# A hybrid attention, retention and MLP block on 8 cores: own-token projections as plain fp32 matmuls on unsplit weights, with more weight buffers

## Chip, cores and metric

The kernel runs on the 8 cores of one Trainium2 chip. Each core computes 64 of the 512 tokens from start to end, without talking to the others, so each streams all weights. The metric is the device time of the slowest core in microseconds.

## The reference

One layer over 512 tokens with 16 meta tokens ahead, width 1024, everything in fp32:

```python
a = _rmsnorm(h, norm_mix_pre)
proj = a @ w_in                              # 1024 x 7680
q_a, k_a, v_a, q_r, k_r, v_r, g_r, gate_a, gate_r = split(proj)
o_a = _window_attention_with_sinks(q_a, k_a, v_a, attn_sinks)   # 16 heads of 64, 4 kv heads, window 128, meta keys
o_r = _retention(q_r, k_r, v_r, g_r)                            # 4 heads of 256, rotary, decay, silu gate
mixed = sigmoid(gate_a) * o_a + sigmoid(gate_r) * o_r
h = h + _rmsnorm(mixed @ w_out, norm_mix_post)
f = _rmsnorm(h, norm_ffn_pre)
f = square(relu(f @ w_up)) @ w_down          # 1024 x 4096, 4096 x 1024
h = h + _rmsnorm(f, norm_ffn_post)
```

## The kernel before

**Steps and slots.** The weights lie in HBM as 66 slots of 1 MB, each of two *steps*. A step is 128 x 1024 fp32 numbers. The list `STEPS` (line 52) sets the order of all the work. A K step is one 128-column tile of the retention keys for all 528 context columns. Every other step is two contraction tiles (128 rows each) of 512 output columns. The order is K 0 (2 steps), qr 0 (4), K 1 (2), kv (4), K 2 (2), qr 1 (4), K 3 (2), then qa, g (two groups of 4 steps each), ga 0, gr 0, v 0, v 1, ga 1, gr 1 (4 each), wo (8), up (8 groups of 4), dn (2 groups of 16): 132 steps. 8 are K, 4 are kv; the other 120 project the core's own 64 tokens only.

**Hi and lo.** To keep fp32's precision with fp32r matmuls, which read a rounded form, weights and activations are split. ACT copies a step to `w_hi` as fp32r (line 514), DVE subtracts it from the raw weights into `w_lo` (line 733); POOL does the subtraction for a part of the steps (line 411), and DVE the copy for a few (line 731). For the own steps the stationary operand is 128 columns wide: 64 of the tokens' high halves and 64 of their low halves. PE multiplies them with the high halves of the weights and then with the low halves, four matmuls of 512 columns a step (line 1232, v steps line 1214 with 256 columns). PSUM then holds two sums in partitions 0 to 63 and 64 to 127.

**Fold.** When a group is done, ACT evacuates its PSUM bank to `evac` (lines 555 and 558), and `fold` on PE (line 1041) multiplies each 128 x 128 piece by `fold64`, two identities on top of one another: this adds the two halves and turns the result so that features lie on partitions. Four plain fp32 matmuls a group, 24 groups. `LAG` sets by how many steps evacuation and fold come later.

**Rest of PE.** Retention scores (`ret_scores`, line 1100, plain fp32), attention scores (line 1066, plain fp32), retention rows (`ret_rows`, lines 1118 to 1120, fp32r; here the scores are multiplied with the context rows, and v projects the result `pa`), turned probabilities (lines 1073 and 1074), attention values (lines 1084 and 1086, plain fp32), head sums and norm sums (lines 1129 and 1137), and `spread_rms` (line 1145), which brings a token's scale onto all partitions. They are hung behind steps by hand, in `aux`.

**Queues.** Each engine walks the same list of steps. `steps_ahead` says how far ACT, DVE and POOL split ahead of PE (ring `w_hi` of 5, later 9 places). The SP queue loads the slots in order; each waits until PE has done with the slot that had its place (`step_done`): 6 places at first, one more from slot `KEYS_FREE_SLOT` on, 7 more from `ROWS_FREE_SLOT` on, when earlier buffers are dead. ACT, DVE and POOL take no instruction out of order, so a wait holds all that stands behind it.

**Joints.** Between wo and up two norms stand in a chain over PE, DVE, POOL and ACT (`h_and_f`): squares, sums on PE, mean square (line 871), power on POOL (line 473), diagonal (line 878), spread on PE, scaling, and then the splitting of `fx` (lines 672 and 953). After dn follows one such norm and the store.

Of the kernel before, what the change touches and what calls it, by code (L numbers as in the profile page):

```python
# [20 lines left out]
F32 = mybir.dt.float32  # L21
# [6 lines left out]
P = 128  # L28
D = 1024
# [16 lines left out]
RAW = 6  # L46
RING = 5
RAW_MORE, RING_MORE = 7, 4
# [30 lines left out]
LAG = {g: int(g[0] not in ("v", "wo") and g not in (("qr", 1), ("ga", 1), ("gr", 1), ("dn", 1))) for g in GROUPS}  # L79

POOL_STEPS = [AT[step] for step in (("g", 0, 2), ("g", 1, 2), ("ga", 0, 2), ("gr", 0, 2), ("v", 0, 2), ("v", 1, 2), ("gr", 1, 0), ("wo", 0, 0), ("wo", 0, 2))]
POOL_STEPS += list(range(AT["up", 0, 2], AT["dn", 0, 0], 4)) + list(range(AT["dn", 0, 2], N_STEPS, 3))

DVE_HI_STEPS = list(range(AT["dn", 0, 4], N_STEPS - 4, 9))
# [15 lines left out]
KEYS_FREE_SLOT, ROWS_FREE_SLOT = AT["g", 0, 2] // 2 + 1, AT["ga", 1, 0] // 2  # L100
SLOT_PLACE, SLOT_TENANT = places(N_STEPS // 2, RAW, {KEYS_FREE_SLOT: 1, ROWS_FREE_SLOT: RAW_MORE})
STEP_PLACE, STEP_TENANT = places(N_STEPS, RING, {AT["wo", 0, 0]: RING_MORE})
# [5 lines left out]
def hybrid_block(nc, x_rows, meta_rows, w_cols, sinks, weights, consts, cos_sin_in, decay_in, mask_in, out):  # L108
    ctx = ExitStack()
    with ctx:  # L110
# [10 lines left out]
        w_hi = keep("w_hi", [P, RING, STEP], F32R)  # L121
# [24 lines left out]
        pa = m_buf("pa", [P, KT, RH, 2 * Q], F32R)  # L146
        xo = m_buf("xo", [P, KT, 2 * Q], F32R)
# [5 lines left out]
        qrot = m_buf("qrot", [P, KT, Q])  # L153
        krot = m_buf("krot", [P, KT, CTX])
# [3 lines left out]
        sink = m_buf("sink", [P, 2, 8])  # L158
        r_hi = m_buf("r_hi", [P, len(TILES), D], F32R)
# [13 lines left out]
        k_part = e_buf("k_part", [P, 4, CTX])  # L173
# [8 lines left out]

        p32 = l_buf("p32", [P, 2, RH * Q])
# [8 lines left out]
        th_a = l_buf("th_a", [P, KT, Q])  # L192
        o_a = l_buf("o_a", [P, KT, Q])
        o_r = l_buf("o_r", [P, KT, Q])
        mx = l_buf("mx", [P, KT, 2 * Q], F32R)
        with ExitStack() as arriving:
            raw_tail = arriving.enter_context(nc.sbuf_tensor("raw_tail", [P, 2, STEP], F32))
        w_lo_tail = l_buf("w_lo_tail", [P, 2, STEP], F32R)
# [3 lines left out]

        ut = keep("ut", [P, UT, 2 * Q], F32R)
        fx = keep("fx", [P, KT, 2 * Q], F32R)
        h = keep("h", [P, KT, Q])
        wy = keep("wy", [P, KT, Q])
        f32_in = keep("f32_in", [P, KT, Q])
        relu = keep("relu", [P, 2, 4 * Q])
        relu2 = keep("relu2", [P, 2, 4 * Q])

        with ExitStack() as arriving:
            raw_more = arriving.enter_context(nc.sbuf_tensor("raw_more", [P, RAW_MORE, 2, STEP], F32))
        w_lo_more = keep("w_lo_more", [P, RAW_MORE, 2, STEP], F32R)
        w_hi_more = keep("w_hi_more", [P, RING_MORE, STEP], F32R)


        ps = ctx.enter_context(nc.psum_tensor("ps", [P, 8, COLS], F32))

        raw_landed = [sem(f"raw_landed{i}") for i in range(RAW + 1 + RAW_MORE)]
        first_landed, hi_ready, hi_dve_ready, step_done = sem("first_landed"), sem("hi_ready"), sem("hi_dve_ready"), sem("step_done")  # L220
        lo_ready, lo_pool_ready = sem("lo_ready"), sem("lo_pool_ready")
# [10 lines left out]
        q_parts, qrot_ready, k_parts, krot_ready = sem("q_parts"), sem("qrot_ready"), sem("k_parts"), sem("krot_ready")  # L232
# [6 lines left out]
        r_hi_ready, r_lo_ready, pa_done, pa_hi_ready, pa_lo_ready = (sem(n) for n in ("r_hi_ready", "r_lo_ready", "pa_done", "pa_hi_ready", "pa_lo_ready"))  # L239
# [3 lines left out]
        or_gated, or_scaled, mixed, mx_hi_ready, mx_ready = (sem(n) for n in ("or_gated", "or_scaled", "mixed", "mx_hi_ready", "mx_ready"))  # L243
        nsq_ready = sem("nsq_ready")
        wy_ready, wy_scaled, h_ready, hw_ready, f_ready, fx_hi_ready, fx_ready = (
            sem(n) for n in ("wy_ready", "wy_scaled", "h_ready", "hw_ready", "f_ready", "fx_hi_ready", "fx_ready"))
        relu_ready, sq_full, u_hi_ready, u_ready = sem("relu_ready"), sem("sq_full"), sem("u_hi_ready"), sem("u_ready")
# [5 lines left out]
        def raw_slot(n):  # L253
            place = SLOT_PLACE[n]
            return raw[:, place] if place < RAW else raw_tail[:] if place == RAW else raw_more[:, place - RAW - 1]
# [5 lines left out]
        def lo_of(s):  # L261

            place = SLOT_PLACE[s // 2]
            slot = w_lo[:, place] if place < RAW else w_lo_tail[:] if place == RAW else w_lo_more[:, place - RAW - 1]
            return slot[:, s % 2, :]

        def hi_of(s):

            place = STEP_PLACE[s]
            return w_hi[:, place, :] if place < RING else w_hi_more[:, place - RING, :]  # L270

        def hi_signal(s):

            count = sum(1 for e in DVE_HI_STEPS if e <= s)
            return (hi_dve_ready, count) if s in DVE_HI_STEPS else (hi_ready, s + 1 - count)
# [6 lines left out]
        def lo_signal(s):  # L282

            count = sum(1 for e in POOL_STEPS if e <= s)
            return (lo_pool_ready, count) if s in POOL_STEPS else (lo_ready, s + 1 - count)

        def steps_ahead(s):

            wide = RING_MORE - (s - AT["up", 0, 0]) // 8 if s >= AT["up", 0, 0] else 0
            return min(s + RING - 1 + max(wide, 0), N_STEPS - 1)  # L290
# [107 lines left out]
        def _(pool):  # L398
# [5 lines left out]
            added, split_steps = [0], [0]  # L404

            def split_until(last):

                while split_steps[0] < len(POOL_STEPS) and POOL_STEPS[split_steps[0]] <= AT[last]:
                    s = POOL_STEPS[split_steps[0]]
                    pool.wait_ge(*hi_signal(s))  # L410
                    nc.gpsimd.tensor_tensor(lo_of(s), raw_of(s), f32(hi_of(s)), ALU.subtract).then_inc(lo_pool_ready, 1)  # L411
                    split_steps[0] += 1
# [23 lines left out]
            def rotate_k(hd):  # L436
                def do():
                    pool.wait_ge(k_parts, hd + 1)
                    if hd == 0:
                        pool.wait_ge(xw_lo_ready, 3)  # L440
                    nc.gpsimd.tensor_tensor(krot[:, 2 * hd, :], k_part[:, 0], k_part[:, 2], ALU.subtract)
                    nc.gpsimd.tensor_tensor(krot[:, 2 * hd + 1, :], k_part[:, 1], k_part[:, 3], ALU.add).then_inc(krot_ready, 1)
# [6 lines left out]
            def relu_squared(idx):  # L449
                def do():  # L450
                    pool.wait_ge(relu_ready, idx + 1)
                    if idx >= 2:
                        pool.wait_ge(u_ready, idx - 1)
                    nc.gpsimd.tensor_tensor(relu2[:, idx % 2, :], relu[:, idx % 2, :], relu[:, idx % 2, :], ALU.mult).then_inc(sq_full, 1)  # L454
                return do

            def own_columns():
# [3 lines left out]
                pool.wait_ge(recent_lo_ready, 1)  # L461
                nc.gpsimd.tensor_copy(xo[:, :, 0:Q], xw_hi[:, :, OWN])
                nc.gpsimd.tensor_copy(xo[:, :, Q:], xw_lo[:, :, OWN]).then_inc(xo_ready, 1)
# [26 lines left out]
            split_until(("ga", 0, 2))  # L490
            scale_probs()
            split_until(("v", 1, 2))
            power(0, 2)()
            split_until(("gr", 1, 0))
            power(1, 2)()
            split_until(("up", 0, 2))
            power(2, 1)()
            power(3, 1)()
            split_until(("up", 1, 2))
            for idx in range(8):  # L500
                relu_squared(idx)()
                split_until(STEPS[AT["up", 0, 2] + 4 * (idx + 3)])
            split_until(STEPS[-1])
# [4 lines left out]
        def _(act):  # L508
            def split(s):
                if s == 1 or s % 2 == 0 or s - 1 in DVE_HI_STEPS:  # L510
                    act.wait_ge(*arrival(s))
# [854 lines left out]
```

## Time and profile before

| what | value |
|---|---|
| median of 3 runs | 327.9 us (327.64 to 331.62) |
| span of the profiled execution, slowest core | 321.4 us |
| spans of the 8 cores | 317.7 to 321.4 us |
| PE, DVE, ACT, POOL busy | 82%, 74%, 57%, 43% |
| moved by DMA | 73.40 MB |
| granted TensorE clock, core 0 | 0.912 of 2.4 GHz |

The span runs from the first to the last instruction; the device time has a little more around it. PE's busy time includes the pipeline's latency, so pieces of PE work are best measured from one start to the next. A plain fp32 matmul stands in the profile as two records.

### The profile page before, as it was taken

The page shows a single profiled execution, that of the slowest core. Times are in us where ns is not written, and L with a number is a line of the kernel's source. Part 1 is how long each engine was busy: PE and PEld are TensorE (multiplying, and loading weights), DVE is VectorE, ACT ScalarE, POOL GpSimd, SP SyncE. Part 2 cuts the span into 40 slices and gives each one's busy share as a digit, 9 for nine tenths or more (in the row PEclk, how much of TensorE's full clock was granted, in tenths as well). Part 3 has the DMA queues.
Part 4 walks back from the last instruction along what each step waited for, and adds up shares of the span by engine and source line. Part 5 has one row for each costly group of instructions (what it writes and reads, how often), then busy time and mean ns, then how long its engine had stood idle before and what let it go on. Part 6 is the DMA issues. An engine that isn't in the chain of part 4 may idle for free.

```text
span 321.4 us, 4855 instructions; the slowest of 8 cores (317.7 to 321.4 us)
## 1 busy us (share of the span) xinstructions
PE 264.2 (82%) x1498; PEld 219.5 (68%) x1498; DVE 239.3 (74%) x231; ACT 181.9 (57%) x251; POOL 137.0 (43%) x83
## 2 busy tenths in 40 slices
PE   2779999999987999989998954399887767596882
PEld 1779996999965999976776743278754535384661
DVE  1594998559399483357488987598999999968922
ACT  0578964524293557259695954478874773429100
POOL 0403983955162211503222712307966687409400
PEclk9979999999997999899997997579999996879596
DMA  6999945519139997139999999969999997000001
GB/s 181 281 371 330 312 157 189 206 34 318 42 130 264 299 371 244 33 143 285 330 334 350 348 335 353 344 224 330 322 332 336 342 355 273 0 1 2 0 0 34
DMA packets 11432, 73.40 MB, mean 228 GB/s; under 512 B 1536, under 2 KB 2048, under 8 KB 3088
## 3 DMA queue, kind: packets, MB, share of 16 engines
q1 hardware_dynamic: 11408, 73.10, 68.2%
q8 instruction: 13, 0.21, 0.3%
q14 instruction: 11, 0.09, 0.1%
HBM read 72.83 MB, written 0.26 MB: 227 GB/s over the span
## 4 chain that ended last, share of the span: by engine, by line
PE 57%; DVE 21%; issue 9%; ACT 5%; DMA 4%; SPq 1%; POOL 1%; DVEq 1%; POOLq 0%; ACTq 0%
PE ps L1232 21%; PE ps L1186 15%; DVE w_lo_more L733 7%; DVE w_lo L733 6%; PE ps L1041 4%; DMA raw<-in_weights 4%; PE ps L1100 3%; DVE ut L958 2%; ACT w_hi L514 2%; PE ps L1118 2%; PE ps L1120 2%; PE ps L1119 2%; DVE diag L878 2%; DVE w_hi L731 1%; PE ps L1199 1%
## 5 line engine op out<-in xcount | busy, mean ns | idle before, releaser
L733 DVE TENSOR_TENSOR w_lo<-raw,w_hi 128x1024 fp32r<-128x1024 f32 x56 | 89.1, 1624 | 26.4 <-ACT w_hi L514 26.2
L514 ACT ACTIVATE w_hi<-raw 128x1024 fp32r<-128x1024 f32 x61 | 62.7, 1054 | 45.6 <-PE ps L1186 21.0
L733 DVE TENSOR_TENSOR w_lo_more<-raw_more,w_hi 128x1024 fp32r<-128x1024 f32 x21 | 33.2, 1619 | 4.2 <-ACT w_hi L514 4.1
L411 POOL TENSOR_TENSOR w_lo<-raw,w_hi 128x1024 fp32r<-128x1024 f32 x7 | 18.3, 2609 | 30.0 <-ACT w_hi L514 30.0
L514 ACT ACTIVATE w_hi<-raw_more 128x1024 fp32r<-128x1024 f32 x26 | 26.3, 1051 | 6.8 <-PE ps L1232 6.8
L1041 PEld LDWEIGHTS ps<-const,evac 128*128 128x128 f32 x192 | 24.9, 194 | 6.1 <-issue 4.6
L1232 PE MATMUL ps<-w_hi,xo 128*128 128x512 f32 x80 | 27.6, 427 | 0.0
L1041 PE MATMUL ps<-const,evac 128*128 128x64 f32 x192 | 24.8, 273 | 2.8 <-ACT evac L555 1.4
L411 POOL TENSOR_TENSOR w_lo_more<-raw_more,w_hi 128x1024 fp32r<-128x1024 f32 x6 | 18.0, 2996 | 13.3 <-ACT w_hi L514 13.3
L555 ACT ACTIVATE evac<-ps 128x512 f32<-128x512 f32 x14 | 8.4, 598 | 25.8 <-PE ps L1232 25.1
L1232 PE MATMUL ps<-w_lo,xo 128*128 128x512 f32 x60 | 19.6, 408 | 3.5 <-DVE w_lo L733 3.5
L411 POOL TENSOR_TENSOR w_lo<-raw,w_hi_more 128x1024 fp32r<-128x1024 f32 x6 | 17.0, 2845 | 8.8 <-ACT w_hi_more L514 8.8
L1186 PE MATMUL ps<-xw_hi,w_hi 128*128 128x264 f32 x128 | 18.3, 296 | 2.3 <-DVE krot L746 1.9
L1186 PEld LDWEIGHTS ps<-xw_hi,w_hi 128*128 128x128 f32 x128 | 17.3, 197 | 3.6 <-issue 3.3
L782 DVE TENSOR_TENSOR k_part<-ps,cos_sin 128x528 f32<-128x528 f32 x16 | 10.2, 699 | 11.2 <-PE ps L1186 11.2
L473 POOL TENSOR_TENSOR rms<-rms,neg_half 64x1 f32<-64x1 f32 (+1 forms) x5 | 3.1, 612 | 35.6 <-DVE rms L871 35.6
L514 ACT ACTIVATE w_hi_more<-raw 128x1024 fp32r<-128x1024 f32 x17 | 17.5, 1052 | 0.8 <-PE ps L1232 0.8
L733 DVE TENSOR_TENSOR w_lo<-raw,w_hi_more 128x1024 fp32r<-128x1024 f32 x11 | 17.6, 1619 | 0.4 <-ACT w_hi_more L514 0.4
L514 ACT ACTIVATE w_hi_more<-raw_more 128x1024 fp32r<-128x1024 f32 x15 | 15.0, 1049 | 4.8 <-PE ps L1232 4.8
L1232 PE MATMUL ps<-w_lo,ut 128*128 128x512 f32 x28 | 12.0, 518 | 6.9 <-DVE w_lo L733 6.9
L1186 PE MATMUL ps<-xw_lo,w_hi 128*128 128x264 f32 x128 | 17.5, 291 | 0.0
L454 POOL TENSOR_TENSOR relu<-relu 128x256 f32<-128x256 f32 x8 | 10.3, 1291 | 16.6 <-ACT relu L679 12.6
(187 smaller groups left out, 639.1 us busy)
## 6 DMA issues: line engine op xcount, KB each, us to landing
raw<-in_weights SPq DMA_DIRECT2D x39, 1024.0 KB, 11.8
raw_more<-in_weights SPq DMA_DIRECT2D x21, 1024.0 KB, 17.6
raw_tail<-in_weights SPq DMA_DIRECT2D x5, 1024.0 KB, 9.8
rows<-in_x_rows SPq DMA_DIRECT2D x4, 512.0 KB, 7.0
raw<-in_weights SPq DMA_DIRECT2D x2, 512.0 KB, 11.9
decay<-in_decay SPq DMA_DIRECT2D x1, 640.0 KB, 23.7
cos_sin<-in_cos_sin SPq DMA_DIRECT2D x1, 528.0 KB, 12.6
out<-wy SPq DMA_DIRECT2D x2, 128.0 KB, 1.8
```

Source lines behind the costliest of these rows:

```text
L411: nc.gpsimd.tensor_tensor(lo_of(s), raw_of(s), f32(hi_of(s)), ALU.subtract).then_inc(lo_pool_ready, 1)
L454: nc.gpsimd.tensor_tensor(relu2[:, idx % 2, :], relu[:, idx % 2, :], relu[:, idx % 2, :], ALU.mult).then_inc(sq_full, 1)
L514: nc.scalar.activation(hi_of(s), raw_of(s), ACT.Copy).then_inc(hi_ready, 1)
L555: nc.scalar.activation(evac[:, j % 2, :], bank(g), ACT.Copy).then_inc(evac_done, 1)
L733: nc.vector.tensor_tensor(lo_of(s), raw_of(s), f32(hi_of(s)), ALU.subtract).then_inc(lo_ready, 1)
L782: last = nc.vector.tensor_tensor(k_part[:, n].rearrange("p (a c) -> p a c", a=2), key_ps[e], cos_sin[:, tab].rearrange("p (a c) -> p a c", ...
L878: nc.vector.tensor_tensor(diag[:, 0:n, :], ident[0:Q, 0:Q].unsqueeze(1).to_broadcast([Q, n, Q]), rms[:, RMS[c]].unsqueeze(2).to_broadcast( ...
L958: nc.vector.tensor_copy(quad(ut, idx)[:, :, 0:Q], relu2[:, idx % 2, :].rearrange("p (m q) -> p m q", m=4)).then_inc(u_hi_ready, 1)
L1041: last = mm(dst[:, m, :], evac[:, FOLDS.index(g) % 2, m * P:(m + 1) * P], fold64, start=True, stop=True)
L1100: last = mm(score_bank(t)[0:r, hd * Q:hd * Q + Q], krot[:, 2 * hd + e, c0:c0 + r], qrot[:, 2 * hd + e, :], start=e == 0, stop=e == 1)
L1186: last = mm(key_ps[part][:, n, :], w[:, k * P:(k + 1) * P], x[:, k, n * HALF:(n + 1) * HALF], start=n_pass == 0 and k == 0, stop=n_pass == ...
L1232: last = mm(bank(g), x[:, k, :], w[:, kk * COLS:(kk + 1) * COLS], start=w is hi and k == 0, stop=w is lo and k == k_last)
```

## The change

The own steps read the raw fp32 weights and 64-column fp32 activations, two plain fp32 matmuls a step instead of four fp32r ones. Both contraction tiles add into the same 64 columns, so PSUM holds one sum in partitions 0 to 63; the fold reads 64 rows and only turns. Splitting is left for the K and kv steps, with a ring of two high halves. `pa`, `mx`, `fx` and `ut` are plain fp32, without the instructions that split them; half of `pa` is taken by DVE instead of ACT, and the squares of up move from POOL to DVE. The factor 0.5 of `mx` goes into the epsilon of its norm. The products of the rotary keys go in part straight to `krot`. Evacuations come at once behind a group's last step, folds 1 or 2 steps behind. The weights get 8 places at first, then 2 more each from slots 18, 27 and 32 on, and 4 more from slot 45 on.

```diff
-RAW = 6
-RING = 5
-RAW_MORE, RING_MORE = 7, 4
+RAW = 8
+HI = 2
...
-LAG = {g: int(g[0] not in ("v", "wo") and g not in (("qr", 1), ("ga", 1), ("gr", 1), ("dn", 1))) for g in GROUPS}
...
+FOLD_LAG = {g: 1 if g[0] in ("v", "wo") or g in (("qr", 1), ("ga", 1), ("gr", 1)) else 2 for g in GROUPS}
+
+SPLITS = [s for s, step in enumerate(STEPS) if step[0] in ("K", "kv")]
...
+KEYS_FREE, SCORES_FREE, ROWS_FREE, MIXER_FREE = 18, 27, 32, 45
...
+SLOT_PLACE, SLOT_TENANT = places(N_STEPS // 2, RAW, {KEYS_FREE: 2, SCORES_FREE: 2, ROWS_FREE: 2, MIXER_FREE: LATE})
...
+        def splits_ahead(s):
+
+            return min(sum(1 for e in SPLITS if e <= s) + HI - 1, len(SPLITS))
...
-                if slot == KEYS_FREE_SLOT:
+                if slot == KEYS_FREE:
                     sp.wait_ge(step_done, AT["K", 3, 1] + 1)
-                    sp.wait_ge(krot_ready, RH)
-                    sp.wait_ge(qrot_ready, 2)
-                if slot == ROWS_FREE_SLOT:
-
-                    sp.wait_ge(pa_done, len(TILES))
-                    sp.wait_ge(sink_exp, 1)
+                if slot == SCORES_FREE:
+                    sp.wait_ge(sc_done, len(TILES))
+                if slot == ROWS_FREE:
+                    sp.wait_ge(pa_done, len(TILES) + 3)
+                if slot == MIXER_FREE:
+                    sp.wait_ge(mx_ready, 2)
...
+            evacuations = {LAST[g]: g for g in GROUPS}
             for s, step in enumerate(STEPS):
                 g = evacuations.get(s)
 
-                at_once = g is not None and (LAG[g] or g in (("wo", 1), ("dn", 1)))
-                if at_once:
+                if g is not None:
                     evacuate(g, LAST[g])
-                split_until(steps_ahead(s))
-                if g is not None and not at_once:
-                    evacuate(g, LAST[g])
+                split_until(splits_ahead(s))
...
-                        last = mm(dst[:, m, :], evac[:, FOLDS.index(g) % 2, m * P:(m + 1) * P], fold64, start=True, stop=True)
+                        last = mm(dst[:, m, :], evac[0:Q, FOLDS.index(g) % 2, m * P:(m + 1) * P], fold64[0:Q], start=True, stop=True)
...
-                pe.wait_ge(*hi_signal(s))
+                if split:
+                    pe.wait_ge(hi_ready, split_count(s))
+                elif s % 2 == 0:
+                    pe.wait_ge(*arrival(s))
...
-                    for w in (hi, lo):
-                        if w is lo:
-                            wait_lo()
-                        for kk in range(2):
-                            k = 2 * part + kk
-                            last = mm(bank(g), x[:, k, :], w[:, kk * COLS:(kk + 1) * COLS], start=w is hi and k == 0,
-                                      stop=w is lo and k == k_last)
+                    parts = len([st for st in STEPS if st[:2] == g])
+                    for kk in range(2):
+                        k = 2 * part + kk
+                        last = mm(bank(g)[0:Q], x[:, k, :], raw_w[:, kk * COLS:(kk + 1) * COLS], start=k == 0,
+                                  stop=k == 2 * parts - 1)
```

## Rows read from the trace of the kernel before

**Rows 1.** The page, part 1: busy us, share of span and instructions by engine.

```profile
PE 264.2 (82%) x1498; PEld 219.5 (68%) x1498; DVE 239.3 (74%) x231; ACT 181.9 (57%) x251; POOL 137.0 (43%) x83
```

**Rows 2.** Busy time by stretch; the second line names the columns.

```profile
core 0: us, PE busy (x) PEld busy (x) DVE busy (x) ACT busy (x) POOL busy (x), PEclk, DMA share, GB/s
...
58.00:70.00 12.00, 12.00 (x97) 11.69 (x96) 5.06 (x5) 4.51 (x6) 10.26 (x4) 1.00 0.26 89
...
146.00:160.00 14.00, 13.62 (x86) 9.80 (x85) 7.58 (x7) 11.24 (x17) 4.17 (x2) 1.00 1.01 305
...
225.00:260.00 35.00, 28.36 (x136) 20.50 (x135) 34.48 (x25) 22.95 (x31) 26.07 (x13) 1.00 1.00 336
```

**Rows 3.** Who waited for whom, PE from 209 to 312 us: us, times, longest.

```profile
PE ps L1232 <- DVE w_lo L733: 8.2, 7, 2.5
PE ps L1232 <- DVE w_lo_more L733: 7.6, 9, 2.1
```

**Rows 4.** The chain that ended last, K stage: start us, us, what.

```profile
19.24 12.43 PE ps L1186 x88
31.68 3.75 PE ps L1232 x16
...
47.19 0.84 PE ps L1041 x8
...
57.37 11.76 PE ps L1186 x96
```

**Rows 5.** The same chain: plain fp32 matmuls.

```profile
80.81 0.53 PE ps L1056 x2
...
112.73 1.96 PE ps L1066 x16
...
152.21 0.57 PE ps L1084 x2
```

**Rows 6.** Timeline of ACT behind the kv group.

```profile
58.68 1.05 ACT L514 ACTIVATE w_hi<-raw 128x1024 fp32r<-128x1024 f32 x1
```

**Rows 7.** The same chain as in rows 4: other work of the mixer.

```profile
104.20 1.08 PE ps L1100 x16
...
107.24 1.79 PE ps L1100 x16
...
149.78 1.00 ACT prob_tm L612
...
171.64 0.56 PE ps L1129 x8
```

**Rows 8.** Timeline of PE, first retention rows (24 matmuls) and what follows.

```profile
120.00 0.28 PE L1118 MATMUL ps<-p_hi,r_hi 128*128 128x256 f32 x1
...
122.87 0.63 PE L1232 MATMUL ps<-w_hi,xo 128*128 128x512 f32 x2
```

**Rows 9.** Groups of PE by form: busy us, mean ns; turned probabilities, interleaved with L1074.

```profile
L1073 PE MATMUL ps<-const,prob 128*128 128x128 f32 x8 | 1.8, 273 | 0.0
```

**Rows 10.** Timeline between wo and up: start us, us, engine, line; idle before.

```profile
193.39 0.60 ACT L555 ACTIVATE evac<-ps 128x512 f32<-128x512 f32 x1 [0.65 <-PE ps L1232]
...
196.16 1.22 DVE L733 TENSOR_TENSOR w_lo<-raw,w_hi_more 128x1024 fp32r<-128x1024 f32 x1
...
198.62 0.22 DVE L878 TENSOR_TENSOR diag<-const,rms 64x64 f32<-64x64 f32 x1 [0.86 <-POOL rms L473]
...
204.52 2.21 DVE L878 TENSOR_TENSOR diag<-const,rms 64x64 f32<-64x64 f32 x1 [0.86 <-POOL rms L473]
...
208.23 0.74 ACT L672 ACTIVATE fx<-f_in 128x256 fp32r<-128x256 f32 x2 [4.58 <-DVE f_in L950]
...
209.31 1.19 PE L1232 MATMUL ps<-w_hi,fx 128*128 128x512 f32 x2 [1.78 <-DVE fx L953]
```

**Rows 11.** The chain again: first matmuls of up, and the last evacuation.

```profile
209.31 7.78 PE ps L1232 x24
...
311.89 0.60 ACT evac L555
```

More of the change, by code:

```diff
@@ L120, in hybrid_block @@
         w_lo = keep("w_lo", [P, RAW, 2, STEP], F32R)
-        w_hi = keep("w_hi", [P, RING, STEP], F32R)
+        with ExitStack() as arriving:
+            raw_hi = arriving.enter_context(nc.sbuf_tensor("raw_hi", [P, HI, STEP], F32))
+        w_hi = keep("w_hi", [P, HI, STEP], F32R)
         const = keep("const", [P, 2 * P + Q + META + 2])
@@ L145, in hybrid_block, with f_buf @@
             rows_low = early.enter_context(nc.sbuf_tensor("rows_low", [P, 4, D], F32R))
-        pa = m_buf("pa", [P, KT, RH, 2 * Q], F32R)
-        xo = m_buf("xo", [P, KT, 2 * Q], F32R)
+        ffn = ExitStack()
+        def f_buf(name, shape):
+            return ffn.enter_context(nc.sbuf_tensor(name, shape, F32))
+        ut, wy, h, fx, relu = (f_buf("ut", [P, UT, Q]), f_buf("wy", [P, KT, Q]), f_buf("h", [P, KT, Q]), f_buf("fx", [P, KT, Q]),
+                               f_buf("relu", [P, 2, 4 * Q]))
+        ffn.close()
+        pa = m_buf("pa", [P, KT, RH, Q])
+        o_a = m_buf("o_a", [P, KT, Q])
+        o_r = m_buf("o_r", [P, KT, Q])
+        th_a = m_buf("th_a", [P, KT, Q])
+        mx = m_buf("mx", [P, KT, Q])
+        xo = m_buf("xo", [P, KT, Q])
         kv_nat = m_buf("kv_nat", [P, COLS])
@@ L153, in hybrid_block @@
         qrot = m_buf("qrot", [P, KT, Q])
+        with ExitStack() as arriving:
+            raw_krot = arriving.enter_context(nc.sbuf_tensor("raw_krot", [P, 2, 2, STEP], F32))
         krot = m_buf("krot", [P, KT, CTX])
@@ L158, in hybrid_block @@
         sink = m_buf("sink", [P, 2, 8])
+        with ExitStack() as arriving:
+            raw_rows = arriving.enter_context(nc.sbuf_tensor("raw_rows", [P, 2, 2, STEP], F32))
         r_hi = m_buf("r_hi", [P, len(TILES), D], F32R)
@@ L181, in l_buf @@
             return later.enter_context(nc.sbuf_tensor(name, shape, dt))
+        raw_tail = l_buf("raw_tail", [P, 2, STEP])
+        with ExitStack() as arriving:
+            raw_late = arriving.enter_context(nc.sbuf_tensor("raw_late", [P, LATE, 2, STEP], F32))
         p32 = l_buf("p32", [P, 2, RH * Q])
@@ L191, in hybrid_block @@
         th = l_buf("th", [P, 2, 4, Q])
[L192 to L198, printed above, removed]
         later.close()
         mixer.close()
[L203 to L214, printed above, removed]
         ps = ctx.enter_context(nc.psum_tensor("ps", [P, 8, COLS], F32))
-        raw_landed = [sem(f"raw_landed{i}") for i in range(RAW + 1 + RAW_MORE)]
-        first_landed, hi_ready, hi_dve_ready, step_done = sem("first_landed"), sem("hi_ready"), sem("hi_dve_ready"), sem("step_done")
-        lo_ready, lo_pool_ready = sem("lo_ready"), sem("lo_pool_ready")
+        raw_landed = [sem(f"raw_landed{i}") for i in range(N_PLACES)]
+        first_landed, hi_ready, lo_ready, step_done = sem("first_landed"), sem("hi_ready"), sem("lo_ready"), sem("step_done")
         rows_landed = [sem(f"rows_landed{i}") for i in range(4)]
@@ L261, in lo_of @@
         def lo_of(s):
-            place = SLOT_PLACE[s // 2]
-            slot = w_lo[:, place] if place < RAW else w_lo_tail[:] if place == RAW else w_lo_more[:, place - RAW - 1]
-            return slot[:, s % 2, :]
+            return w_lo[:, SLOT_PLACE[s // 2], s % 2, :]
         def hi_of(s):
[L269 to L275, printed above, removed]
+            return w_hi[:, SPLITS.index(s) % HI, :]
         def arrival(s):
@@ L280, in arrival, with split_count @@
             return (first_landed, 16) if s == 0 else (raw_landed[place], 16 * SLOT_PLACE[:s // 2 + 1].count(place))
[L282 to L290, printed above, removed]
+        def split_count(s):
+            return SPLITS.index(s) + 1
+        def splits_ahead(s):
+            return min(sum(1 for e in SPLITS if e <= s) + HI - 1, len(SPLITS))
         def rows_of(t):
@@ L402, in _ @@
             pool.wait_ge(prepared, 1)
[L404 to L412, printed above, removed]
+            added = [0]
             def rsqrt(dst, src):
@@ L508, in _ @@
         def _(act):
-            def split(s):
-                if s == 1 or s % 2 == 0 or s - 1 in DVE_HI_STEPS:
-                    act.wait_ge(*arrival(s))
-                if STEP_TENANT[s] is not None:
-                    act.wait_ge(step_done, STEP_TENANT[s] + 1)
-                nc.scalar.activation(hi_of(s), raw_of(s), ACT.Copy).then_inc(hi_ready, 1)
             done = [0]
             def split_until(last):
-                while done[0] <= last:
-                    if done[0] not in DVE_HI_STEPS:
-                        split(done[0])
+                while done[0] < last:
+                    s = SPLITS[done[0]]
+                    act.wait_ge(*arrival(s))
+                    if done[0] >= HI:
+                        act.wait_ge(step_done, SPLITS[done[0] - HI] + 1)
+                    nc.scalar.activation(hi_of(s), raw_of(s), ACT.Copy).then_inc(hi_ready, 1)
                     done[0] += 1
@@ L663, in h_and_f @@
             def h_and_f():
-                split_until(AT["up", 0, 0] - 1 + RING - 1 + RING_MORE // 2)
                 act.wait_ge(sums_done, 3)
@@ L668, in h_and_f @@
                     nc.scalar.activation(quad(sq, c), quad(h, c), ACT.Square).then_inc(nsq_ready, 1)
-                split_until(AT["up", 0, 0] - 1 + RING - 1 + RING_MORE)
-                for c in range(2):
-                    act.wait_ge(f_ready, c + 1)
-                    nc.scalar.activation(quad(fx, c)[:, :, 0:Q], quad(f32_in, c), ACT.Copy).then_inc(fx_hi_ready, 1)
             def take_relu(idx):
@@ L690, in _ @@
             xw_hi_part(1)()
-            split_until(0)
+            split_until(1)
             xw_hi_part(2)()
             xw_hi_part(3)()
-            split_until(RING - 2)
+            split_until(2)
             aux = {
@@ L725, in _ @@
         def _(dve):
-            def split(s):
-                if s in DVE_HI_STEPS:
-                    dve.wait_ge(*arrival(s))
-                    if STEP_TENANT[s] is not None:
-                        dve.wait_ge(step_done, STEP_TENANT[s] + 1)
-                    nc.vector.tensor_copy(hi_of(s), raw_of(s)).then_inc(hi_dve_ready, 1)
-                dve.wait_ge(*hi_signal(s))
-                nc.vector.tensor_tensor(lo_of(s), raw_of(s), f32(hi_of(s)), ALU.subtract).then_inc(lo_ready, 1)
             done = [0]
             def split_until(last):
-                while done[0] <= last:
-                    if done[0] not in POOL_STEPS:
-                        split(done[0])
+                while done[0] < last:
+                    s = SPLITS[done[0]]
+                    dve.wait_ge(hi_ready, split_count(s))
+                    nc.vector.tensor_tensor(lo_of(s), raw_of(s), f32(hi_of(s)), ALU.subtract).then_inc(lo_ready, 1)
                     done[0] += 1
@@ L778, in do @@
                         dve.wait_ge(trig_landed, 16)
+                        dve.wait_ge(xo_ready, 1)
+                        dve.wait_ge(xw_lo_ready, 3)
                     else:
                         dve.wait_ge(krot_ready, hd)
[L781 to L784 removed]
+                    for e in range(2):
+                        nc.vector.tensor_tensor(krot[:, 2 * hd + e].rearrange("p (a c) -> p a c", a=2), key_ps[0],
+                                                cos_sin[:, e].rearrange("p (a c) -> p a c", a=2), ALU.mult)
+                        last = nc.vector.tensor_tensor(k_part[:, e].rearrange("p (a c) -> p a c", a=2), key_ps[1],
+                                                       cos_sin[:, 1 - e].rearrange("p (a c) -> p a c", a=2), ALU.mult)
+                        last.then_inc(k_parts if e else k_cos, 1)
                 return do
@@ L979, in _ @@
                 xw_lo_part(i)()
-            split_until(RING - 2)
+            split_until(2)
             aux = {
@@ L1002, in _ @@
                     urgent[step]()
-                split_until(steps_ahead(s))
+                split_until(splits_ahead(s))
                 for do in aux.get(step, ()):
@@ L1120, in do @@
                         last = mm(dst, x_lo, p_hi[0:r, t, :], start=False, stop=end, skip_group_check=True)
-                    last.then_inc(pa_done, 1)
+                        if f == KT - 1 or end and f % 2:
+                            last.then_inc(pa_done, 1)
                 return do
@@ L1150, in step_products @@
                 kind, idx, part = step
-                hi, lo = hi_of(s), lo_of(s)
+                split = kind in ("K", "kv")
+                hi, lo = (hi_of(s), lo_of(s)) if split else (None, None)
+                raw_w = raw_of(s)
                 g = (kind, idx)
```

167 lines of the change are left out of this document (62 added, 105 removed).

## The prediction

> **What bounds the kernel now.** I read the page's busy line first [rows 1]: no engine is full, PE has 82% of the span and DVE 74%. An average of that kind says little, so next came the stretches [rows 2]. From 58 to 70 us PE is busy all the time while DVE works 5 us of 12; there PE sets the pace. From 225 to 260 us it is the other way round: DVE is busy 34.5 of 35 us, PE 28.4, and the DMA share is 1.00. The waits of PE in the second half name what it lacks: the low halves that DVE makes (8.2 and 7.6 us in 16 waits, [rows 3]). So the first 87 us belong to PE, the MLP to the splitting (ACT's copy, then DVE's subtraction) and the weight stream, and between them PE waits a little for everybody. The change takes away the splitting. What has to be asked is what PE's own work becomes.
>
> **Own steps before.** Of the 132 steps 120 project own tokens (all but 8 K and 4 kv). Each issues four 512-column fp32r matmuls. Sixteen of them run in 3.75 us [rows 4], 0.234 us each, 0.94 us a step; 512 columns at 2.4 GHz take 0.213 us, so that is one cycle a column and 0.021 us on top. 120 steps are 113 us of PE.
>
> **Own steps after.** Each issues two plain fp32 matmuls of 512 columns (a v step four of 256). The trace has no plain fp32 matmul of 512 columns, but three shorter ones [rows 5]. The attention scores (8 matmuls of 144 columns) stand as 16 records in 1.96 us: a plain fp32 matmul is two records, each 0.1225 us for 144 columns. One cycle a column would be 0.060, two are 0.120. The meta values (256 columns, 16 weight columns) take 0.53 us for their two records, two cycles a column being 0.427, and the attention values (256 columns, 64 weight columns as in the new steps) 0.57 us. So a plain fp32 matmul costs four cycles a column, and fewer weight columns do not make it shorter. A 512-column one is 2 x 0.427 us. On top of each record comes at least the 0.0025 us of the scores' row, and at most the 0.021 us of the fp32r row. I take the scores' row, since it is of the same kind: 0.429 a record, 1.72 us a step. The other end, 0.448, gives 1.79 and 9 us more over 120 steps. Accumulating both contraction tiles in the same columns saves no pass: they run one behind the other.
>
> The Trainium skill, page "TensorE: Matmul & The Clock Gate", section "Back-to-back issue gap", has a warm gap of columns over 2.4 GHz plus about 2.5 ns. The scores' row agrees with it and the fp32r row (21 ns) does not; by the rule the sum would be the one below, by the fp32r row 9 us more.
>
> So PE's own-token work grows from 113 to 206 us. The 93 us more are not hidden: PE had 57 us idle in the whole span. This decides the case.
>
> **The folds.** The 24 folds keep their eight records (0.84 us, [rows 4]) but now read 64 rows between matmuls of 128. A change of row count is visible where attention values alternate 128 and 16 rows: 0.57 us against 2 x 0.213, 0.14 us for each change [rows 5]. Two changes make a fold about 1.09 us. It could be nothing (-6 us in all), if 64 rows behave as 128.
>
> **Sum along PE.** I lay the new order end to end, since with nothing to split PE waits for landed weights alone.
>
> - Start of the first K step: unchanged, 19.2 us [rows 4].
> - K stage: first pair of K steps 12.4, three more at 11.8 each, kv steps 9.3 (from the end of the fold at 48.03 to 57.37), 8 qr steps x 1.72 = 13.8, two folds 2.2, turned keys and meta values 1.5: 74.5 us. A new wait comes in: the high half of K step 12 is now made only after the evacuation of kv on ACT, because the ring has two places (`splits_ahead`, and `evacuate` stands ahead of `split_until`). Before, the evacuation did not hold PE: K went on at 57.37. The next copy on ACT behind it ended at 59.73 [rows 6]; PE will stand 2.4 us. Behind that copy DVE's low half waits too, but it is wanted only in the third pass. End: 96.1.
> - Mixer, qa to gr 1: 40 steps x 1.72 = 68.8; nine folds 9.8; retention scores 4 x 1.79 + 1.08 = 8.2 [rows 7]; attention scores 2.0; retention rows 5 x 2.87 = 14.4 [rows 8]; turned probabilities 1.7 [rows 9]; attention values 8 x 0.57 = 4.6; two head sums at 0.56 [rows 7] and two spreads, taken as the same, 2.5 with the row changes of the spreads. ACT now evacuates gr 0 (0.7 us) before it copies the turned probabilities (about 0.9 and 1.0, [rows 7]), and PE covers only one step of 1.7: 1 us of wait. 113.0 us. End: 209.1.
> - wo: 8 steps 13.8 and two folds 2.2. The last mixing chain on DVE, about 4.5 us behind gr 1's last step, now lies under four wo steps and a fold (8 us). End: 225.1.
> - Norms between wo and up: before, from 193.25 (just ahead of the evacuation) to 209.31, 16.1 us [rows 10]. Out go the split at 196.16 that kept DVE from the mean square (1.0), the second diagonal at 2.21 instead of 0.22 us while a POOL split ran beside it (2.0), and the splitting of fx from 208.23 on (1.0). 12.1 us. End: 237.2.
> - up and dn: 64 steps x 1.72 = 110.1; nine folds 9.8; norm sums 0.5; and 2.2 us for the half clock after the pause (24 matmuls in 7.78 us instead of 5.6, [rows 11]). 122.6 us. End: 359.8.
> - Tail, unchanged: from 311.75 to 321.4, 9.7 us [rows 11]. End: 369.5 us.
>
> The profiled execution spans 321.4 us and the median of the runs is 327.9. With the same 6.5 us between them the forecast is 376 us.
>
> **Edits that cost nothing, and their cover.** The weight stream: 64 steps at 1.72 us take a 1.05 MB slot every 3.4 us, folds aside, and 336 GB/s [rows 2] bring one in 3.1; in the mixer PE takes one in 5.6. With 8 places in the beginning and 18 at last the stream stays ahead; more places bring nothing to a PE that is full. If that cover went, every slot would cost as much as the rate falls behind 305 GB/s. The waits of SP for keys, scores, rows and mixer are for slots 8 to 18 ahead of PE. The key products written into krot, the halved pa work, the squares moved from POOL to DVE and the dropped hi and lo parts lie on DVE, ACT and POOL, which lose over 150 us of splitting together and lie under PE steps twice as long.
>
> **Rivals.**
> - *Narrow weights make plain fp32 cheap* (faster). If 64 weight columns let a record run at one cycle a column, a step stays at 0.94 us and the sum falls by 93 us to 276; the stream then sets the MLP's pace and the time is about 290. It wins from a record of 0.327 us down (48 us less over 480 records), and only then. Against it: the attention values have 64 weight columns and take 0.285 us a record for 256 columns. 0.07, 0.02 of it within 2%.
> - *The weight load does not hide* (slower). If each record paid the 0.07 us that the attention values show over two cycles a column, 512 records cost 37 us more: 413. Against it: the scores have wider weights and pay 0.0025. 0.05.
> - *The clock does not hold* over 330 us of dense work (slower). For it: many stretches are under 1.00. Against it: 58 to 70 us is dense at 1.00, and 146 to 160 us, with the plain fp32 matmuls of 64 weight columns, is at 1.00 too [rows 2]. At the mean of the profiled core, 0.91, the 328 us that PE sets would take 32 more: 408. The Trainium skill, same page, section "Seeing it yourself", says that a die goes to 13/16 of the clock once three of its cores run dense matmuls; that would be 76 us more, 452. The dense rows at 1.00, on a chip with eight busy cores, do not show it. 0.06.
>
> **How the numbers follow.** Likeliest, 0.82: 376 us. Range: down 10 us for folds without their row changes (6), the kv wait hidden (2) and clock dips that stay away; up 16 us for records of 0.448 (9) and some microseconds of waits not seen: 366 to 392. About 2% can be told apart by this measurement; 2% above 327.9 is 334. Only the first rival ends below: faster 0.05, same 0.02, slower 0.93.
>
> **What would show it.** In the profile after: own-step matmuls as 128 x 64 records, two per matmul, 0.43 us from start to start; a step of 1.72 us; PE busy for nearly all of 19 to 360 us except 12 us behind wo; DVE and POOL busy less than half of now; K going on about 2.4 us after kv; no second diagonal of 2 us; PE waiting for no DMA in the MLP. A step of 0.9 us, or long waits of PE for landed weights, would make the prediction wrong.

## The result and the profile after

The changed kernel takes 383.2 us (median of 4, 380.4 to 384.0). Against the kernel before on the same chip (327.6 to 331.7 us) the ratio is 1.163, 95% interval 1.153 to 1.173: slower. The forecast was 376 us, 366 to 392. In some executions of these kernels two to four cores of a die have a lower granted clock than the others and set a longer time; times and ratios of the experiments leave those out, while the four times of the kernel before just given lie where its executions with such cores lie in the later sets (327 to 332 us, without them 321 to 326), so the change costs nearer 18% than 16%.

The page of the profiled execution, parts 1 and 2, against [rows 1]:

```profile
span 381.4 us, 4069 instructions; the slowest of 8 cores (374.2 to 381.4 us)
...
PE 353.9 (93%) x1498; PEld 191.3 (50%) x1498; DVE 66.4 (17%) x119; ACT 66.7 (17%) x126; POOL 40.4 (11%) x47
...
PE   2799997999999999998999999499999999999992
```

DVE has lost 173 us of work, ACT 115 and POOL 97; PE has gained 90 and is busy in nearly every slice. PE has 1498 records in both profiles: an own step is four records before (four fp32r matmuls) and after (two plain fp32 ones, two records each).

The chain that ended last (start us, us, what), against [rows 4], [rows 5], [rows 7] and [rows 11]:

```profile
31.09 7.01 PE ps L1160 x16
...
50.05 1.03 PE ps L968 x8
...
61.96 0.96 ACT w_hi L479
...
123.44 1.93 PE ps L1028 x16
125.37 1.86 PE ps L1160 x4
127.23 2.16 PE ps L993 x16
...
178.35 0.95 PE ps L1014 x2
179.31 1.04 PE ps L1012 x2
...
219.78 0.42 PE ps L1074 x2
...
234.56 1.88 PE ps L1160 x4
...
246.72 0.23 DVE diag L820
...
248.49 12.97 PE ps L1160 x24
...
318.79 27.61 PE ps L1160 x64
...
372.23 0.60 ACT evac L513
```

Sixteen records of own steps take 7.01 us; they took 3.75. In dn 64 records take 27.61 us, 0.4314 each, 1.73 us a step. A step that stands alone between work of another shape takes 1.86 (line 1160 at 125.37). A fold takes 1.03 where it took 0.84. Near 178 us a pair of records grows from 0.57 to 1.04: the clock was halved there.

What PE waited for on that core (us, times, longest), all waits after the prologue that are over 0.6 us:

```profile
PE ps L1074 <- DVE diag L820: 4.4, 3, 1.5
PE ps L1120 <- ACT w_hi L479: 2.6, 1, 2.6
...
PE ps L1066 <- ACT sq L622: 1.9, 1, 1.9
...
PE ps L968 <- ACT evac L513: 1.6, 2, 1.0
PE ps L1066 <- ACT sq L615: 1.2, 2, 0.6
PE ps L1012 <- ACT prob_tm L570: 1.2, 1, 1.2
PE ps L1160 <- DVE fx L885: 0.7, 1, 0.7
```

No wait for weights is among them, and none for DVE's low halves ([rows 3]).

### The profile page after: what moved, and what is told of

Its sections match the earlier page's. It is cut to its first block, busy times and chain, and to the rows that moved or that the text cites. A ratio compares the mean times of both kernels' runs of the same rounds, so it can differ in the third digit from the quotient of the medians.

```text
span 381.4 us, 4069 instructions; the slowest of 8 cores (374.2 to 381.4 us)
## 1 busy us (share of the span) xinstructions
PE 353.9 (93%) x1498; PEld 191.3 (50%) x1498; DVE 66.4 (17%) x119; ACT 66.7 (17%) x126; POOL 40.4 (11%) x47
## 4 chain that ended last, share of the span: by engine, by line
PE 92%; DMA 2%; issue 2%; ACT 2%; DVE 1%; SPq 0%; POOL 0%; DVEq 0%; POOLq 0%; ACTq 0%
PE ps L1160 52%; PE ps L1120 13%; PE ps L968 7%; PE ps L1145 4%; PE ps L1028 2%; DMA m_in<-in_meta_rows 2%; PE ps L1046 2%; PE ps L1047 1%; PE ps L1048 1%; PE ps L956 1%; PE ps L1133 1%; PE ps L1136 1%; PE ps L1014 1%; PE ps L1066 1%; PE ps L1012 1%
## 5 line engine op out<-in xcount | busy, mean ns | idle before, releaser
L1160 PE MATMUL ps<-raw,xo 128*64 128x512 f32 x128 | 58.6, 598 | 0.0
L968 PEld LDWEIGHTS ps<-const,evac 64*128 64x128 f32 x192 | 23.9, 193 | 18.5 <-issue 18.3
L1160 PE MATMUL ps<-raw,fx 128*64 128x512 f32 x64 | 30.8, 637 | 0.7 <-DVE fx L885 0.7
L968 PE MATMUL ps<-const,evac 64*128 64x64 f32 x192 | 27.3, 284 | 1.6 <-ACT evac L513 1.6
L1160 PE MATMUL ps<-raw,ut 128*64 128x512 f32 x64 | 28.0, 592 | 0.0
L678 DVE TENSOR_TENSOR w_lo<-raw,w_hi 128x1024 fp32r<-128x1024 f32 x12 | 17.8, 1494 | 31.2 <-ACT w_hi L479 31.2
L1120 PEld LDWEIGHTS ps<-xw_hi,w_hi 128*128 128x128 f32 x128 | 17.4, 200 | 7.6 <-issue 7.6
L1160 PEld LDWEIGHTS ps<-raw,fx 128*64 128x64 f32 x64 | 9.0, 146 | 19.4 <-issue 19.2
L1145 PE MATMUL ps<-raw,pa 128*64 128x256 f32 x64 | 18.1, 443 | 0.0
L1120 PE MATMUL ps<-xw_hi,w_lo 128*128 128x264 f32 x128 | 17.0, 285 | 0.0
L1120 PEld LDWEIGHTS ps<-xw_lo,w_hi 128*128 128x128 f32 x128 | 16.5, 192 | 0.0
L479 ACT ACTIVATE w_hi<-raw 128x1024 fp32r<-128x1024 f32 x12 | 12.5, 1054 | 22.4 <-PE ps L1120 9.9
```

Of the source, the lines that this page charges most:

```text
L479: nc.scalar.activation(hi_of(s), raw_of(s), ACT.Copy).then_inc(hi_ready, 1)
L678: nc.vector.tensor_tensor(lo_of(s), raw_of(s), f32(hi_of(s)), ALU.subtract).then_inc(lo_ready, 1)
L968: last = mm(dst[:, m, :], evac[0:Q, FOLDS.index(g) % 2, m * P:(m + 1) * P], fold64[0:Q], start=True, stop=True)
L1120: last = mm(key_ps[part][:, n, :], w[:, k * P:(k + 1) * P], x[:, k, n * HALF:(n + 1) * HALF], start=n_pass == 0 and k == 0, stop=n_pass == ...
L1145: last = mm(dst[:, :, u, :], pa[:, k, 2 * idx + u, :], wk, start=k == 0 and u == 0, stop=k == KT - 1, skip_group_check=True)
L1160: last = mm(bank(g)[0:Q], x[:, k, :], raw_w[:, kk * COLS:(kk + 1) * COLS], start=k == 0, stop=k == 2 * parts - 1)
```

## The experiments

The theory that was tested is theory A: plain fp32 costs two cycles a column in each of its two records, these run one behind the other, and PE's length decides. Its rivals: the width of the stationary operand matters; the time is lost in waits for weights or in the order of the other engines.

### The two contraction tiles in two halves of the array

```diff
-                        last = mm(bank(g)[0:Q], x[:, k, :], raw_w[:, kk * COLS:(kk + 1) * COLS], start=k == 0,
-                                  stop=k == 2 * parts - 1)
+                        last = mm(bank(g)[kk * Q:kk * Q + Q], x[:, k, :], raw_w[:, kk * COLS:(kk + 1) * COLS], start=k == kk,
+                                  stop=k == 2 * parts - 2 + kk)
...
-                        last = mm(dst[:, m, :], evac[0:Q, FOLDS.index(g) % 2, m * P:(m + 1) * P], fold64[0:Q], start=True, stop=True)
+                        last = mm(dst[:, m, :], evac[:, FOLDS.index(g) % 2, m * P:(m + 1) * P], fold64, start=True, stop=True)
```

(The v steps likewise; the evacuations take all 128 rows.)

> The changed kernel with one thing undone: the two contraction tiles of an own step no longer add into the same 64 columns. The first goes to weight columns and PSUM partitions 0 to 63, the second to 64 to 127, and the fold adds the two halves with all 128 rows. Same matmuls, same number of records (two per matmul, 512 columns each). Theory A (plain fp32 costs two cycles a column in each record, and the changed kernel is slow because its matmuls run strictly one behind the other in one half of the array): if the two halves of the array work at the same time, a step falls from 1.73 us to about 0.87 us (the second record of one tile beside the first of the other), 120 steps save up to 103 us; the weight stream then takes over in the MLP (64 steps at no less than 1.56 us a step after the lead of 14 to 18 slots is used up), so about 285 to 300 us. Theory B (the array takes one fp32 matmul at a time whatever its columns): no change, 380 to 385 us, minus the row change of the folds (24 x 0.2 us). Theory C (the time is lost in waits for weights, not in PE): no change either.

Measured: 282.3 us in the profiled execution, slowest core 280.5, where the kernel before had 321.6 to 325.7 on that chip. Of the chain:

```profile
31.38 3.58 PE ps L1160 x16
...
46.92 0.84 PE ps L968 x8
...
96.66 1.03 PE ps L968 x8
...
243.62 13.88 PE ps L1160 x64
```

The same 64 records of dn take 13.88 instead of 27.61 us, 0.217 each, while the mean duration of one stays 0.59 us: two are under way at a time. Theory A holds, theories B and C fall: nothing has changed but where the second tile goes and, with it, the rows of evacuation and fold (24 folds at up to 0.2 us), and 101 us went. One step of the expectation missed: with 18 places the weight stream does not take over in the MLP, PE waits for no landed weight there, and the time is below the 285 to 300 us expected. The Trainium skill, page "TensorEngine Tiling (Array Packing)", section "Key Properties", says that tiles of the array run weight loads and matmuls in parallel; the trace agrees, with a factor of 1.99.

### 128 stationary columns instead of 64

```diff
-                        last = mm(bank(g)[0:Q], x[:, k, :], raw_w[:, kk * COLS:(kk + 1) * COLS], start=k == 0,
+                        pair = x[:, k // 2 * 2:k // 2 * 2 + 2, :].rearrange("p k q -> p (k q)")
+                        last = mm(bank(g), pair, raw_w[:, kk * COLS:(kk + 1) * COLS], start=k == 0,
```

(The v steps likewise.)

> The changed kernel with 128 weight columns in the own steps instead of 64: each matmul takes this contraction tile and its neighbour of the activations as stationary columns, and the upper 64 output partitions are never read (the output is not the reference's, since the lower half holds the even tile both times). Theory A: a record stays at 0.431 us, the span stays within 3 us of 381; if anything 2 to 3 us less, since the 0.13 us that a step pays beside work of another shape would go. The rival that width matters (a narrow stationary operand makes the record shorter, or its weight load is exposed): the record changes by 0.05 us or more and the span by 25 us or more.

Measured: the cores of one die had a mean granted clock of 0.89 and spanned 398 us, so the other die is read. Its cores span 375.9 to 378.8 us (after: 374.2 to 374.9 on the same four). The chain of core 5:

```profile
167.33 1.91 PE ps L1162 x4
170.99 1.73 PE ps L1162 x4
...
312.94 27.66 PE ps L1162 x64
```

0.432 us a record against 0.431: the width is nothing. The rival of narrow weights falls, and so does that of exposed weight loads. The single step beside work with 128 columns now takes 1.72 to 1.77 us instead of 1.86; those behind a 64-row fold or a spread, and one behind scores, take 1.91. So the span did not get the 2 to 3 us shorter that the expectation allowed for: these four cores are 1 to 4 us longer.

### One contraction tile instead of two

```diff
-                    for kk in range(2):
+                    for kk in range(1):
                         k = 2 * part + kk
                         last = mm(bank(g)[0:Q], x[:, k, :], raw_w[:, kk * COLS:(kk + 1) * COLS], start=k == 0,
```

(The v steps likewise; `stop` moves to the last matmul that is left.)

> The changed kernel with the second contraction tile of every own step left out: one plain fp32 matmul a step instead of two (v: two of 256 columns instead of four). Half of the contraction is missing from the output. All waits, loads, folds and evacuations stay. Theory A: PE loses 0.86 us in each of 120 steps, 103 us; what then shows is the weight stream, so 275 to 300 us. Theory C (waits for weights or the order of the other engines set the time): it moves by less than 20 us.

Measured: 281.8 us, 101 us less than the changed kernel. That is 0.85 us for each of 120 steps, and the same time as with both tiles side by side. The waits and loads were all still there, and PE waited for no landed weight.

### Six weight places throughout

```diff
-RAW = 8
+RAW = 6
...
-SLOT_PLACE, SLOT_TENANT = places(N_STEPS // 2, RAW, {KEYS_FREE: 2, SCORES_FREE: 2, ROWS_FREE: 2, MIXER_FREE: LATE})
+SLOT_PLACE, SLOT_TENANT = places(N_STEPS // 2, RAW, {})
```

> The changed kernel with 6 weight places from start to end instead of 8 growing to 18. Theory A: PE takes a slot every 3.5 us or more and a load takes 3 to 6 us to land, so 6 places keep PE fed: no change within 1%. If the added buffers carry the kernel: slower by 2% or more, with PE waiting for landed weights.

Measured: 383.7 us (380.8 to 384.0), against 383.2. The added places bring nothing. The same edit on the kernel with two halves:

> The kernel with the two contraction tiles in the two halves of the array, and 6 weight places throughout instead of 8 growing to 18. Theory A: with 0.87 us a step PE takes a slot every 1.8 us, faster than the 3.1 us that the stream needs, so it lives on what was loaded ahead; with 6 places that store is 6 slots instead of 18. The MLP's 32 slots then take 32 x 3.1 = 99 us instead of 69: about 310 us or more, with PE waiting for landed weights. Rival: places bring nothing there either, 282 us.

Measured: 304.8 to 306.0 us, a little under the 310 expected, ratio to before 0.942 (0.933 to 0.951), where 18 places gave 282.3. PE's waits and a stretch of the MLP (columns as in [rows 2]):

```profile
PE ps L1160 <- DMA raw<-in_weights: 16.5, 17, 1.9
```

```profile
225.00:290.00 65.00, 47.68 (x228) 18.16 (x229) 2.55 (x6) 5.29 (x11) 0.00 (x0) 1.00 1.00 344
```

With PE at 0.87 us a step the places are worth 23 us; with PE at 1.73 us nothing. Same edit, two prices.

### ACT's order turned round in two places

```diff
+                if g == ("kv", 0):
+                    split_until(splits_ahead(s))
+                if g == ("gr", 0):
+                    probs_turned()
                 if g is not None:
                     evacuate(g, LAST[g])
                 split_until(splits_ahead(s))
```

(`probs_turned` leaves its old place behind gr 0's last step.)

> The changed kernel with two pieces of ACT's order turned round: the copy of the next weights to high halves ahead of the kv evacuation, and the copies of the turned probabilities ahead of gr 0's evacuation. Theory A (PE's order end to end, so a wait of PE costs its own length): the wait of 2.6 us behind kv and that of 1.2 us ahead of the attention values go, 3.8 us less; and if the stretch at half clock that some cores have around the attention values (13.7 us at half clock, about 7 us lost, on the slowest core) comes from that wait, it goes as well and the slowest core gains up to 10 us: 372 to 380 us. Rival: the half clock there has another cause (the 16-row matmuls of the attention values); then 379 to 380 us with the same stretch at half clock.

Measured: 373.9 us (373.6 to 373.9), 9.3 less than the changed kernel. The wait ahead of the attention values is gone, that behind kv fell from 2.6 to 1.1 us. That is 2.7 us. Most of the rest is the clock. Stretches around the attention values, after and then here (the clock is the third number from the right):

```profile
170.00:192.00 22.00, 20.78 (x68) 10.02 (x67) 0.43 (x1) 4.38 (x8) 0.00 (x0) 0.69 0.60 197
```

```profile
170.00:190.00 20.00, 20.00 (x95) 11.18 (x93) 0.42 (x1) 5.74 (x11) 0.00 (x0) 1.00 0.84 290
```

A mean of 0.69 over 22 us is 13.7 us at 1.2 GHz, 6.8 us lost. Without the wait of 1.2 us no core of this profile is at the lower level there. The 16-row matmuls are still in place, so they alone do not bring it about at this place. The wait alone does not either: all eight cores of the changed kernel had it, and two of them, 2 and 3, fell. And a wait is not always needed: on core 3 of this profile the level falls at 141.3 us, in the middle of dense PE work without any wait, behind the 16-row matmuls of the retention rows, and is back at 148.2 us (3.4 us lost; here the slice of the page at 140 us has a 6):

```profile
PEclk9999999999999996999999999599999999999997
```

Four of the eight cores have such a stretch between 130 and 160 us here, three in the changed kernel. So the parts of the 9.3 us are not all separated, nor are the two turns of the order from each other.

On the kernel with two halves:

> The kernel with the two contraction tiles in the two halves of the array (column halves 0 to 63 and 64 to 127, a step of 0.87 us) and both turns of ACT's order. Theory A: PE still sets the pace there, so the waits of 2.6 and 2.0 us go in full: 282 becomes about 277 us, up to 7 less where a core had half clock around the attention values. Rival (the weight stream already bounds it): no gain, 282 us.

Measured: 293.7 to 296.2 us in all 8 executions, each with two cores at a mean clock of 0.86 to 0.87 and spans of 289 to 294 us; the other six cores spanned 267 to 273. The slowest core was not at the clock that the expectation assumed, so this shows neither its 277 us nor its rival. The same kernel once more:

> The kernel of two array halves with both turns of ACT's order once more. In the first set one die stood at a lower granted clock in every execution and spanned 292 to 293 us, while the cores of the other spanned 268 to 272 us. Theory A: with both dies undisturbed the slowest core spans 272 to 275 us, so 274 to 278 us of device time, 4 to 8 us less than without the turns. Rival: the shorter version always pulls a die to the lower clock; then 293 to 296 us again.

(In the first set it was a pair of cores each time, not a whole die.) Measured: 272.8 to 274.9 us in three executions, ratio to before 0.846 (0.835 to 0.856). The other five had the lower clock on a pair of cores and took 293.4 to 296.6 us. So it is not always pulled down, and the turns of ACT's order are worth 7 to 10 us here too, against 282.3 us on another chip. This is the fastest version of the study; its slower executions too are below every one of the kernel before (321.0 us at least).

### The kernel before with every own-step matmul twice

```diff
-                            last = mm(bank(g), x[:, k, :], w[:, kk * COLS:(kk + 1) * COLS], start=w is hi and k == 0,
-                                      stop=w is lo and k == k_last)
+                            for again in range(2):
+                                last = mm(bank(g), x[:, k, :], w[:, kk * COLS:(kk + 1) * COLS], start=w is hi and k == 0 and not again,
+                                          stop=w is lo and k == k_last and again == 1)
```

(The v steps likewise.)

> The kernel before with every own-step matmul issued twice into the same sum: eight fp32r matmuls a step, about 1.87 us of PE, with all the splitting, the 9-place ring and the old weight buffers left as they are. The own projections come out doubled. Theory A (PE's length per step decides, and what DVE, ACT and POOL do is covered once PE takes 1.7 us a step or more): the same sum with 1.87 instead of 1.73 us a step, 385 to 400 us, and PE waits for DVE fall from 22 us to under 8. Rival (taking the splitting away gains its 40 us whatever PE does): 415 us or more.

Measured: 385.9 us. Of its chain, and a stretch of the MLP:

```profile
317.53 29.58 PE ps L1234 x128
```

```profile
245.00:366.00 121.00, 121.00 (x556) 99.46 (x557) 85.71 (x64) 60.30 (x71) 48.27 (x24) 0.98 0.45 157
```

Steps of 1.85 us, PE busy for all of 121 us, and DVE, ACT and POOL splitting beside it at no cost: no wait for a low half is left (20.3 us before). With all its splitting and the old buffers this kernel is within 3 us of the changed one, although its own steps are 0.12 us longer, so taking the splitting away is worth next to nothing once PE needs 1.7 to 1.85 us a step. At 0.9 us a step the change with two halves gains about 40 us, 282.3 against 321.6 and more. Not all of that is the splitting: PE's step is itself 0.07 us shorter (8 us in 120 steps), and with six places throughout only 16 to 21 us are left of the gain. What the splitting alone is worth there was not measured.

## Why the prediction was right, and where it missed

**The price of a plain fp32 matmul** carried the case and held. Forecast 0.429 us a record and 1.72 a step, measured 0.431 and 1.73. Nearest the truth was the row of the same kind (the scores), not the fp32r row.

**The sum**, by the end of each stage on the profiled core, in us. The K stage is counted from 19.2 us as in the forecast. The row read for that start ([rows 4]) is not the first K matmul but the ninth record of the first pair, with 88 of its 96 records. In the changed kernel this pair starts at 17.4 and ends at 31.1 us, where the sum has 31.6.

| stage | forecast | measured | length forecast | length measured |
|---|---|---|---|---|
| K | 96.1 | 96.9 | 76.9 | 77.7 |
| mixer | 209.1 | 219.8 | 113.0 | 122.9 |
| wo | 225.1 | 236.4 | 16.0 | 16.6 |
| norms | 237.2 | 248.5 | 12.1 | 12.1 |
| up, dn | 359.8 | 372.1 | 122.6 | 123.6 |
| tail | 369.5 | 381.4 | 9.7 | 9.3 |

**Mixer, 9.9 us short.** Two terms were missing. 6.8 us are the half clock around the attention values. The wait ahead of them was forecast (1.0, measured 1.2 us), what followed it was not: the step costed the wait at its own length. The order experiment showed that the half clock there goes when the wait goes; that the wait sets it off by itself is not shown, as six cores had the one without the other. The other 3 us are mostly a change of shape in each single step: 1.86 instead of 1.73 us. With 128 stationary columns it takes 1.72 to 1.77, so it is mostly the change between 64 and 128 columns. The prediction had allowed for changes of row count in the folds alone.

**Folds.** Forecast 1.09 us, measured 1.03 and 0.1 more on the step behind. The cause named was half of it: behind a K step the fold takes 1.03 us with 64 rows and 0.84 with 128 (at 50.05 after, at 46.92 with two halves), so the row count does cost 0.2; but behind an own step the 128-row fold costs 1.03 as well (at 96.66), there for the column count.

**The wait behind kv** was forecast at 2.4 us and is 2.6. **The norms** came out to the tenth: no second diagonal of 2 us is left (0.23 at 246.72). **Tail** (9.3 for 9.7) and **ramp** (24 records in 12.97 us where 10.35 would do, 2.6 for 2.2) held.

**From span to device time** the prediction added 6.5 us. That step failed: the changed kernel's profiled execution has a slowest core of 381.4 us and a device time of 383.2 us, 1.8 apart, and the kernel before, in an execution with all cores at 0.90 or more, 320.0 and 321.6. The 6.5 compared a profile without slow-clocked cores (321.4) to a median of other executions (327.9) whose cores are not on record, but whose times are those of executions that have them. This error, 4.7 us too much, hid part of the 11.9 us that the sum was short. That the forecast of 376 came nearer than its working was luck: with 1.8 us it would have been 371.3.

**Weights**: in the changed kernel PE waits for no landed weight, and 6 places do as well as 18. **Rivals**: narrow weights, exposed loads and a lower clock in the changed kernel were each refuted, the last by a mean of 0.953 to 0.974 on every core of its profile and 0.98 to 1.00 from 250 to 360 us; what the clock took beside the ramp was mainly the one stretch in the mixer, which no rival named.

## What to carry to other kernels

Work taken from helper engines is worth only what PE waits for: the same change was worth some 40 us at 0.9 us a step, and taking the splitting away nothing at 1.8; the same buffers were worth 23 us and nothing. So sum up PE's new length first, at four cycles a column for plain fp32. Where a stationary operand has 64 columns, as here, and two contraction tiles follow one another, put them into different column halves and add the halves in a step that exists anyway; here this turned 383 into 282 us.

## What the runs showed of the hardware that was not expected

- A wait of 1.2 us on PE and the 16-row matmuls behind it were followed by 13.7 us at the 1.2 GHz level on the slowest core, 8 us with the wait itself; all eight cores had the wait, two had such a stretch there and six had none. With ACT's order turned, the cores were also more even: 368.4 to 372.1 us instead of 374.2 to 381.4.
- A change of the stationary shape between matmuls (64 to 128 columns, or 128 to 64 rows) costs 0.13 to 0.19 us. The Trainium skill, page "TensorEngine Tiling (Array Packing)", section "Key Properties", says that a change of tiling mode drains the engine; the rows agree, with these prices.
- The kernels that fill all 128 columns with plain fp32 often had cores at a mean clock under 0.9: 3 of 3 executions with 128 stationary columns, and with two halves 3 of 6, then 2 of 5 with six places, and 13 of 16 with ACT turned. The kernels with 64 columns had none in any of 15 (4 of the changed kernel, 6 with six places, 4 with ACT turned, 1 with one contraction tile, whose lowest core is at 0.935; the others have 0.953 at least). The profile with 128 columns, core by core:

```profile
core 3: 397.8 us, clock 0.892
core 4: 378.4 us, clock 0.957
```

  The kernel before had such executions too, with cores at 0.83 to 0.85 in 11 of the 21 in the two sets beside the last version; with its own-step matmuls doubled it had none under 0.963 in its one execution. The Trainium skill, page "TensorE: Matmul & The Clock Gate", section "Seeing it yourself", says that a whole die goes to 13/16 of the clock once three of its cores run dense matmuls. The changed kernel, with all eight cores dense, shows none of it. With 128 stationary columns four cores of one die were at 0.81 from 80 to 100 us, as the page has it, and the other four, with the same work, at 1.00. With two halves it was mostly a pair: cores 0 and 1 at 0.81 from 80 to 120 us, and cores 2 and 3 of the same die at 1.00. There the measurement decides against the page. The price is about 21 us with two halves (293.4 to 296.6 against 272.8 to 274.9). Why these kernels are hit and why single pairs of cores is open.
